# Sparse-attention key selection moved ahead of block 0's routing; masks added to the scores by TensorE

### What does this kernel compute?

```python
h = rmsnorm(x)*(1+sc1) + sh1;  proj = h @ w_in[l]      # hgrn2, attention, indexer, gates
def block(args):                                       # dsa_mix: 128 queries against 512 keys
    s = jnp.einsum('bqhd,bsd->bqhs', qib, k_idx)       # 8 index heads
    I = jnp.einsum('bqh,bqhs->bqs', wb, jax.nn.relu(s)) * idx_scale
    I = jnp.where(causal[None], I, -jnp.inf)
    _, sel = lax.top_k(I, topk)                        # 128 keys of at most 512
    sc = jnp.einsum('bqgrd,bqkgd->bqgrk', qg, kg) * att_scale
    sc = sc - slopes * dist                            # ALiBi, 8 heads
    p = jax.nn.softmax(jnp.where(valid, sc, -jnp.inf), axis=-1)
    o = jnp.einsum('bqgrk,bqkgd->bqgrd', p, vg)
merged = sigmoid(ga)*(ya @ w_a) + sigmoid(gb)*(yb @ w_b)
x = x + g1*(merged @ w_out)
h2 = rmsnorm(x)*(1+sc2) + sh2                          # then PEER: 8 heads x 16 experts per token
a = gelu(einsum('td,thkd->thk', h2, u[eidx]))          # rows of u and v are gathered
x = x + g2*einsum('thk,thkd->td', gates*a, v[eidx])
```

### Which lines change?

Three parts. First, the index projections move from beside block 0's routing to right behind the input projections, with their weights loaded into a slot of the weight ring; block 1's index scores are made beside the transposes of `ya`, its selection runs on VectorE between the heads of block 0, block 2's index scores are made there too and its selection runs in pieces in block 0's chain from `ya0` to the scores `sc0`; block 3's index scores are made beside the heads of block 2. Second, block 0's gathered rows get 13 slots in place of 10, block 0's scores, queries and other small tiles get new places, the dot product writes its unused products over the row that it reads, the quarters get new places in the order, and the routing of the later blocks' first heads is put between the last quarters. Third, TensorE adds the distances and masks to the scores: a second matmul into the same PSUM with the identity scaled by the head's slope; VectorE then only takes the maximum from PSUM, and ScalarE's exponential reads PSUM. The two gates that stood for the projections' place are the first two of the 16. Cut to its core:

```diff
-    RING0 = 10
+    RING0 = 13
...
+    for j in range(5):
+        plan(("idx_in", j), "A")
...
     FIRST_GATES = {1: ("ga0", 0), 3: ("ga0", 1), 5: ("gb0", 0), 7: ("gb0", 1)}
-    gates_left = [("ga", j) for j in range(KD)] + [("gb", j) for j in range(KD)]
-    BESIDE = {}
-    for b in range(NB):
-        BESIDE[b] = [gates_left.pop(0) for _ in range(4)]
-    assert not gates_left
-
+    INDEX_BESIDE = {0: 2, 2: 3}
     QUARTERS0 = 4 * PH
     V_LAG, ADD_LAG = 6, 7
-    TOPK_HOOK = {b: [4 + 6 * (b - 1) + n for n in range(4)] for b in LATER}
-    HEAD_HOOK = {b: {2: 8 + 6 * (b - 1), 5: 9 + 6 * (b - 1)} for b in LATER}
-    YA_HOOK, YB_HOOK = {3: 22, 7: 23}, {3: 24, 7: 25}
-    OUT_HOOK = [26, 27, 28, 29]
-    QUERY_HOOK = list(range(30, QUARTERS0 + ADD_LAG))
+    gates_left = [("ga", j) for j in range(KD)] + [("gb", j) for j in range(KD)]
+    GATES_FIRST = [gates_left.pop(0) for _ in range(2)]
+    quarters_left = list(range(QUARTERS0 + ADD_LAG))
+    BESIDE = {}
+
+    def beside(place, what):
+        BESIDE[place] = [("gate", gates_left.pop(0)) if c == "g" else ("quarter", quarters_left.pop(0)) for c in what]
+
+    beside("first", "qgqgqgqgqgqg")
+    for h in (2, 5):
+        beside(("head", 1, h), "gq")
+    beside("between", "gqgq")
+    for h in (2, 5):
+        beside(("head", 2, h), "q")
+    for n in range(4):
+        beside(("select", n), "gq")
+    for h in (1, 4, 7):
+        beside(("head", 3, h), "q")
+    for j in (3, 7):
+        beside(("ya", j), "q")
+    for j in (3, 7):
+        beside(("yb", j), "q")
+    for n in range(4):
+        beside(("out", n), "q")
+    QUERY_QUARTERS = list(quarters_left)
+    for j in (0, 1, 2, 3, 5, 7, 9, 11, 13):
+        beside(("query", j), "q")
+    beside(("query", 15), "q" * len(quarters_left))
+    assert not gates_left and not quarters_left
...
-    for b in LATER:
-        for h in range(IH):
-            plan(("I", b, h), "A")
-        for quarter, key in enumerate(BESIDE[b]):
-            plan(key, "A")
-            plan_hook(TOPK_HOOK[b][quarter])
-        plan_heads(b)
+    plan_beside("first")
+    plan_heads(1)
+    plan_beside("between")
+    plan_heads(2)
+    for n in range(4):
+        plan_beside(("select", n))
+    plan_heads(3)
...
-        I_t, wk, dm = VG[:, 0:512], VG[:, 512:1024], VG[:, 1024:1536]
+        wk = VG[:, 512:1024]
+        scores = {1: VG[:, 0:256], 2: VG[:, 1152:1536], 3: VG[:, 0:512]}
+        dm = {0: VG[:, 1024:1152], 1: scores[1], 2: scores[2], 3: scores[3]}
         rl = v3(VG, 2, 512, 1536)
-        zz = v3(VG, 2, 512, 2560)
+        slopes = v3(VG, AH, P, 2560)
...
-        h2T0, qyT0, skT0 = v3(VG, KD, P, 2048), v3(VG, 16, P), v3(T2, 16, P)
-        sc0 = v3(WR, 16, P, 4096)
+        h2T0, qyT0, skT0 = v3(XR, KD, P, 2048), v3(WR, 16, P, 14336), v3(T2, 16, P)
+        unread0 = WR[:, 14336:15360]
+        sc0 = [v3(SM, 4, P, 1024), yaT[:, :, 0:P], hT[:, 0:4, 0:P], hT[:, 4:8, 0:P]]
...
-            at = 6144 + number % RING0 * D
-            return WR[:, at:at + D]
+            slot = number % RING0
+            if slot == RING0 - 1:
+                return XR[:, 3 * D:4 * D]
+            return WR[:, 4 * D + slot * D:5 * D + slot * D]
...
+                    if number == 10:
+                        pool.wait_ge(filled, fills[("sc0", 3)] + 1)
...
-                act.wait_ge(z_ready, n + 1)
+                act.wait_ge(top_ready, n + 1)
                 if n >= 2:
                     act.wait_ge(filled, fills[("pT", (n - 2) // AH, (n - 2) % AH)] + 1)
-                nc.scalar.activation(pp[:, n % 2, 0:W], zz[:, n % 2, 0:W], ACT.Exp,
-                                     bias=st[:, 16 + n:17 + n], accum_out=st[:, 64 + n:65 + n]).then_inc(p_ready, 1)
+                k = fills[("S", b, h)]
+                nc.scalar.activation(pp[:, n % 2, 0:W], PS[:, k % BANKS, 0:W], ACT.Exp,
+                                     bias=st[:, 16 + n:17 + n], accum_out=st[:, 64 + n:65 + n]).then_inc(act_read, 1)
...
+            tile_loaded(pe, "idx")
+            for j in range(4):
+                half = slice(j % 2 * P, j % 2 * P + P)
+                done(product(("idx_in", j), [(w_index[j // 2][:, k, half], hT[:, k, P:SEQ]) for k in range(KD)], TG))
+            done(product(("idx_in", 4), [(w_index[2][:, k, :], hT[:, k, :]) for k in range(KD)]))
...
+            def index_scores(b, h):
+                s = slice((h % 2) * HD, (h % 2 + 1) * HD)
+                done(product(("I", b, h), [(iqT[s, h // 2, b * P:(b + 1) * P], ikT[s, 0:(b + 1) * P])], (b + 1) * P))
+
             def att_scores(b, h):
                 g, r = h // AR, h % AR
                 q = qT[g * HD:(g + 1) * HD, b * AR + r, :]
-                done(product(("S", b, h), [(q, kT[g * HD:(g + 1) * HD, 0:(b + 1) * P])], (b + 1) * P))
+                W = (b + 1) * P
+                ps = bank(("S", b, h))
+                nc.tensor.matmul(ps[:, 0:W], q, kT[g * HD:(g + 1) * HD, 0:W], start=True, stop=False)
+                if h == 0:
+                    if b == 0:
+                        pe.wait_ge(slopes_set, AH)
+                        pe.wait_ge(d_masked, 1)
+                    else:
+                        pe.wait_ge(d_ready, b)
+                done(nc.tensor.matmul(ps[:, 0:W], slopes[:, h, :], dm[b], start=False, stop=True))
...
+                if b == 0:
+                    fill_read(pe, ("idx_in", 4))
+                for h in (2 * b, 2 * b + 1):
+                    index_scores(1, h)
...
+            for h in range(AH):
+                V.tensor_scalar(slopes[:, h, :], ident[:, :], 2.0 ** (-8.0 * (h + 1) / AH), None, ALU.mult)\
+                 .then_inc(slopes_set, 1)
...
             def masked_scores(b, h):
 
-                W, n = (b + 1) * P, AH * b + h
-                ps = ready(("S", b, h))
-                if n >= 2:
-                    dve.wait_ge(p_ready, n - 1)
-                z = zz[:, n % 2, 0:W]
-                take(V.scalar_tensor_tensor(out=z, in0=dm[:, 0:W], scalar=2.0 ** (-8.0 * (h + 1) / AH),
-                                            in1=ps[:, 0:W], op0=ALU.mult, op1=ALU.add))
-                fill_read(dve, ("S", b, h))
-                V.tensor_reduce(st[:, 16 + n:17 + n], z, AX.X, ALU.max, negate=True).then_inc(z_ready, 1)
+                n = AH * b + h
+                V.tensor_reduce(st[:, 16 + n:17 + n], ready(("S", b, h))[:, 0:(b + 1) * P], AX.X, ALU.max,
+                                negate=True).then_inc(top_ready, 1)
+
+            def beside(place):
+                for kind, what in BESIDE.get(place, ()):
+                    if kind == "quarter":
+                        hook(what)
 
             def heads(b):
                 masked_scores(b, 0)
                 for h in range(AH):
                     if h + 1 < AH:
                         masked_scores(b, h + 1)
-                    if b and h in HEAD_HOOK[b]:
-                        hook(HEAD_HOOK[b][h])
+                    if b == 0:
+                        select(1, 2 * h, 2 * h + 2)
+                    if b in INDEX_BESIDE:
+                        add_index(INDEX_BESIDE[b], h)
+                    beside(("head", b, h))
                     if h:
                         head_out(b, h - 1, AH * b + h - 1)
                 head_out(b, AH - 1, AH * b + AH - 1)
 
+
+            index_number = [0]
+
+            def add_index(b, h):
+
+                n, W = index_number[0], (b + 1) * P
+                fill_read(dve, ("I", b, h))
+                weight = iw[:, b * IH + h:b * IH + h + 1]
+                if h == 0:
+                    V.tensor_scalar(scores[b], rl[:, n % 2, 0:W], weight, None, ALU.mult).then_inc(relu_used, 1)
+                else:
+                    V.scalar_tensor_tensor(out=scores[b], in0=rl[:, n % 2, 0:W], scalar=weight,
+                                           in1=scores[b], op0=ALU.mult, op1=ALU.add).then_inc(relu_used, 1)
+                index_number[0] += 1
+                dve.wait_ge(relu_used, n + 1)
+
+            def select(b, r0, r1):
+
+                W = (b + 1) * P
+                if r0 == 0:
+                    last = scores[b][:, b * P:(b + 1) * P]
+                    step(V.tensor_scalar(wk[:, 0:P], dist0[:, 0:P], 0.5, FUTURE, ALU.is_ge, ALU.mult))
+                    step(V.tensor_tensor(last, last, wk[:, 0:P], ALU.add))
+                for r in range(r0, r1):
+                    src = scores[b] if r == 0 else wk[:, 0:W]
+                    step(V.max(selw[:, 0:8], src))
+                    step(V.match_replace(wk[:, 0:W], selw[:, 0:8], src, TAKEN))
+                if r1 == TOPK // 8:
+                    step(V.tensor_scalar(wk[:, 0:W], wk[:, 0:W], 0.5 * (TAKEN + FUTURE), BARRED, ALU.is_ge, ALU.mult))
+                    V.scalar_tensor_tensor(out=dm[b], in0=dist0[:, 0:W], scalar=float(-b * P),
+                                           in1=wk[:, 0:W], op0=ALU.add, op1=ALU.add).then_inc(d_ready, 1)
...
+            for h in range(IH):
+                add_index(1, h)
```

(143 more changed lines are left out.)

148 lines of the change are left out of this document (74 added, 74 removed).

### Where does the old version spend its time?

One profiled execution on the slowest core, in us unless ns is written; L12 is line 12 of the kernel. 1 busy time (PEld: TensorE's weight loads), 2 busy tenths in 40 slices (PEclk: granted clock), 3 DMA queues, 4 the chain that ended last, 5 costly groups with the idle time before them and its releaser, 6 DMA issues.

```text
span 1919.0 us, 15334 instructions
## 1 busy us (share of the span) xinstructions
PE 1511.0 (79%) x4716; PEld 741.2 (39%) x4716; DVE 1277.1 (67%) x3113; ACT 425.3 (22%) x1045; POOL 765.0 (40%) x721
## 2 busy tenths in 40 slices
PE   5999889994638469988969777777877768777777
PEld 2544644852314145754624322222322223323332
DVE  5556322678777965844585777777777778777754
ACT  2214422122112031021132222222222222222211
POOL 0000000354455635744575444444544444444541
PEclk8999989996767769989979999989999998999999
DMA  9842235786576857989899999999999999999995
GB/s 360 304 163 86 88 110 205 276 316 229 209 310 222 329 195 313 399 317 344 312 402 420 421 421 422 420 423 421 422 421 421 422 420 411 415 422 421 414 418 239
DMA packets 121908, 637.19 MB, mean 332 GB/s; under 512 B 15457, under 2 KB 15585, under 8 KB 72161
## 3 DMA queue, kind: packets, MB, share of 16 engines
q0 software_dynamic: 96768, 536.91, 69.6%
q1 hardware_dynamic: 25058, 99.29, 13.7%
HBM read 634.06 MB, written 2.10 MB: 332 GB/s over the span
## 4 chain that ended last, share of the span: by engine, by line
PE 41%; DMA 34%; DVE 15%; issue 4%; POOL 4%; ACT 2%; SPq 1%; DVEq 0%; ACTq 0%; POOLq 0%
PE PS L1040 21%; DMA WR<-in_peer_uv,idx_now 17%; PE PS L1331 12%; DMA MODS<-in_peer_uv,idx_now 9%; DMA FQ<-in_peer_uv,idx_now 4%; DVE WR L1816 2%; PE PS L1161 2%; PE PS L1295 2%; DMA WR<-in_peer_u,AI 2%; POOL WR L672 1%; PE PS L1046 1%; POOL WR L650 1%; DVE VG L1722 1%; DVE selw L1721 1%; POOL WR L636 1%
## 5 line engine op out<-in xcount | busy, mean ns | idle before, releaser
L1331 PE MATMUL PS<-WR,SM 128*128 128x512 f32 x1056 | 497.0, 620 | 147.5 <-ACT SM L993 147.5
L1816 DVE CUSTOM_DVE_ANT_0 WR<-WR,HT 128x1024 f32<-128x1024 f32 x264 | 321.3, 1225 | 164.7 <-DMA WR<-in_peer_uv,idx_now 133.7
L672 POOL DMA_INDIRECT WR<-in_peer_uv,idx_now x232 | 266.2, 1147 | 300.9 <-PE PS L1331 284.5
L1331 PEld LDWEIGHTS PS<-WR,SM 128*128 128x128 f32 x1056 | 200.0, 196 | 442.4 <-issue 236.4
L636 POOL DMA_INDIRECT WR<-in_peer_u,AI x128 | 143.6, 1122 | 205.7 <-DVE onorm L1601 122.3
L650 POOL DMA_INDIRECT WR<-in_peer_v,idx_now x128 | 136.7, 1068 | 180.7 <-PE PS L1161 147.0
L1016 ACT ACTIVATE aw<-aw 128x2 f32<-128x2 f32 x177 | 36.0, 203 | 689.3 <-DVE aw L1816 689.3
L1040 PE MATMUL PS<-HT,WR 128*128 128x384 f32 (+1 forms) x448 | 162.0, 520 | 0.1
L1331 PE MATMUL PS<-FQ,SM 128*128 128x512 f32 x240 | 115.2, 625 | 33.0 <-ACT SM L993 33.0
L993 ACT ACTIVATE SM<-ident,aw 128x128 f32<-128x128 f32 x384 | 130.0, 386 | 32.7 <-DVE aw L1822 19.6
L1040 PE MATMUL PS<-WR,HT 128*128 128x512 f32 (+1 forms) x320 | 128.7, 562 | 0.0
(11 more groups left out here) (307 smaller groups left out, 2070.7 us busy)
## 6 DMA issues: line engine op xcount, KB each, us to landing
WR<-in_w_packed SPq DMA_DIRECT2D x30, 1024.0 KB, 7.6
WR<-in_w_in SPq DMA_DIRECT2D x4, 4096.0 KB, 13.8
XR<-in_w_ada SPq DMA_DIRECT2D x16, 1024.0 KB, 5.3
WR<-in_w_ada SPq DMA_DIRECT2D x4, 2048.0 KB, 13.2
WR<-in_w_out SPq DMA_DIRECT2D x1, 4096.0 KB, 13.1
WR<-in_peer_uv,idx_now POOLq DMA_INDIRECT x232, 18.6
WR<-in_w_in SPq DMA_DIRECT2D x1, 3072.0 KB, 12.6
WR<-in_peer_v,idx_now POOLq DMA_INDIRECT x160, 7.3
```

The costliest lines, as they stand in the source:

```text
L672: pool.indirect_dma_start(at, None, table[0], bass.IndirectOffsetOnAxis(ap=index, axis=0)).then_inc(arrived, 16)
L1331: last = nc.tensor.matmul(sums_of(head // PH)[:, h, :], diag[:, k, :], v[:, 512 * h:512 * h + 512], start=head % PH == 0 and k == 0, stop= ...
L1816: V.tensor_tensor_reduce(u, u, h2[:, head // PH, :], 1.0, 0.0, ALU.mult, ALU.add, products[:, k:k + 1]).then_inc(u_used, 1)
```

### How long did it take before?

| | |
|---|---|
| median of 3 runs | 1921.47 us (lowest 1915.85) |
| profiled execution, its time and its span | 1920.7 us, 1919.0 us |
| TensorE (PE) busy | 1511.0 us, 79% |
| VectorE (DVE) busy | 1277.1 us, 67% |
| GpSimd (POOL) busy | 765.0 us, 40% |
| ScalarE (ACT) busy | 425.3 us, 22% |
| DMA moved | 637.19 MB, mean 332 GB/s |
| chain that ended last, by engine | PE 41%, DMA 34%, DVE 15%, issue 4%, POOL 4% |

### What did the forecast say?

The last thousand microseconds were taken as bound by row gathers of blocks 1 to 3, the stage from 400 to 900 us as deciding. +20 - 29 + 20 - 70 - 15 = -74, 10 in hand: -64, 1857 us, range 1815 to 1898.

### Did it help?

Run time stayed within half a per cent, up by 0.33%.

The changed kernel takes 1926.03 us, median of 20 runs (1919.03 to 1932.25), against 1920.43 us of the kernel before; the ratio is 1.0033, with a 95% interval of 1.002 to 1.0046. That is 6 us slower, where 64 us faster was forecast. One of the 20 runs of the kernel before took 5205.11 us and stands outside the ratio, which compares fast runs; the others took 1913.73 to 1923.73 us. The profiled execution took 1932.25 us, with a span of 1930.4 us; it is the longest of the 20, 6 us above their median.

What follows compares the result with a forecast made beforehand.

Steps and rivals of the forecast that it cites:

- A later start of block 0's chain: The stage from 400 to 900 us starts about 20 us later, as index projections move ahead of 250 us.
- the middle stage: Stage from 400 to 900 us, nothing saturated, said to decide; terms -29, +20, -70 and -15 us, 10 kept in hand.
- What bounds the end: Last thousand microseconds: bound by row gathers of blocks 1 to 3, DMA share 1.01 from 1000 to 1800 us.
- It can only let it begin earlier.: Row gathers of blocks 1 to 3: the change leaves that work alone and can only start it earlier; no size given.
- The five index projections: Four query-index projections (21 us) and the key one (8 us) leave the stage from 400 to 900 us: 29 us less.
- + 10: 10 us kept in hand for gathers that now collide with weight loads.
- TensorE's idle time: From 400 to 750 us TensorE is idle 125 us, waiting for work queued on VectorE; 70 us to be recovered.
- the mask products: TensorE's added score products in the stage from 400 to 900 us: roughly 20 us more, estimated from 24 score products.
- a better clock: TensorE, at a mean granted clock of 0.77 from 400 to 750 us: 15 us recovered from a better clock.
- The rival named in the prediction: Denser order meets gathers and VectorE's serial dots; 20 us idle recovered, eaten by later start and mask products: about 1925 us.

Runs made afterwards that it cites:

- the other six kernels: Changed kernel with last quarters one per query, two per query, projections cut, one per query plus cut, or no mask products; kernel before with quarters spread: 1887.86 to 1959.45 us.

### Why was the prediction wrong?

**The main cause.** The last stage, some 990 us of gathers for token blocks 1 to 3 (the later blocks) at a DMA share of 1.01, starts when the later blocks' first gathers find free slots, and these are the slots of the last rows gathered for block 0, which goes ahead of the others. A slot is free when TensorE has added its row, and TensorE adds them in quarters, four rows at a time. The change put the last three quarters behind the scores of the last of 16 queries; before, the last quarter stood behind those of the ninth. TensorE reached the last query 35.5 us earlier (923.5 against 959.0 us), and the first gather still went out at 928.0 us against 923.7. With the last twelve quarters of the changed kernel packed onto the first eight queries and nothing else altered, it went out at 891.9 us and the kernel took 1894.81 us, 28 us less by the ratios to the kernel before (0.9886 against 1.0033). With only its last nine quarters spread in the same way, up to the last query, the kernel before lost 39 us (1959.45 us). So the 35.5 us that TensorE's order had gained were all given back at the handover from block 0's gathers to the later blocks'. The packing shows this for 28 us of the 70 between forecast and result. A later start of block 0's chain (39 us in place of 20) and a smaller gain in the middle stage (75 us in place of 84) are the next two terms.

**What bounds the end.** The prediction said that the last thousand microseconds are bound by gathers and are left alone. That held: from 1000 to 1800 us the DMA share is 1.01 in both, VectorE busy 592.7 and 592.4 us, and from the last of the later blocks' first 32 dot products to the end it is 945.5 us before and 947.4 after.

**"It can only let it begin earlier."** This is the step that failed. The prediction said this of the gathers of the last stage. It took the gain of TensorE's order as the gain of the gathers' start, and never asked which instruction lets the first gather go. The diff named it: a quarter at each of queries 0, 1, 2, 3, 5, 7, 9, 11, 13, and the rest at 15. From the last query's scores to the first later gather the kernel before has -35.3 us (923.7 - 959.0), the changed one +4.5 (928.0 - 923.5): a loss of 39.8 us which has no term in the sum.

**The start of block 0's chain, forecast 20 us later.** It is 39 us later: block 0's last router scores end at 406.6 us against 367.4. The five index projections are 27.7 us, forecast as 29, on a TensorE that has no gap to take them: before, it is busy for all of the 56.3 us from 150 us to the start of the recurrence. TensorE by start time, before and after. The first line is the last of the input projections before (it ends at 197.4 us), and after it is the five index projections that now stand behind them (196.2 to 223.9 us). Then come the transpose that begins the recurrence, L1046/L1089, and block 0's last router scores, L1247/L1315:

```profile
169.79 27.63 PE L1040 MATMUL PS<-WR,HT 128*128 128x512 f32 x64
...
206.31 0.60 PE L1046 MATMUL PS<-ident,T 128*128 128x128 f32 x4
...
365.37 2.01 PE L1247 MATMUL PS<-T,VG 128*128 128x128 f32 x16
```

```profile
196.23 27.67 PE L1083 MATMUL PS<-HT,WR 128*128 128x384 f32 x80
...
232.79 0.60 PE L1089 MATMUL PS<-ident,T 128*128 128x128 f32 x4
...
404.55 2.01 PE L1315 MATMUL PS<-T,WR 128*128 128x128 f32 x16
```

The recurrence begins 26.5 us later (232.8 against 206.3), so the 13 us in which TensorE was idle from 150 to 250 us lie behind this point and took up nothing: the 43.7 us from the start of the recurrence still have 12.4 us idle, 13.1 before. The other 13 us of the 39 come up behind this point, where index scores and the first selection now stand; which of them costs how much was not tried. The first softmax maximum of block 0 comes 30 us later (279 against 249), its last 36 (317 against 281). With seven eighths of the projections' products left out, the changed kernel took 1902.54 us, 25 us less by the ratios.

**The middle stage, forecast 84 us shorter** (-29 + 20 - 70 - 15 + 10). It was right in size: from block 0's last router scores to the last query's scores 591.6 us became 516.9, 74.7 less. TensorE's idle time in it fell from 138.7 to 79.7 us, 59 us where 70 were forecast. Its busy time fell by 15.7 us (452.9 to 437.2), although the mask products (27.4) take up what the index projections leave (27.7); a better clock was forecast to give 15, and the mean granted clock rose only from 0.85 to 0.87, so how much of it is the clock is not shown. That the idle time would come back was right too. TensorE's waits in this stage, of the kernel before (from 370 to 960 us), with the wait for the exponentials at the head:

```profile
PE PS L1046 <- ACT T L842: 96.0, 8, 21.2
```

The 96.0 us became 32.8 (410 to 930 us, after). By the Trainium skill, *Perfetto Trace Analysis*, section "Optimization Strategy", one finds the gaps on the engine that one optimizes and then the instruction that will raise the semaphore it waits for. The trace agrees for both stages, but the engine changes at the handover: in the middle stage the gaps on TensorE lead to VectorE and ScalarE, and from 880 us on the gap that counts is on GpSimd's queue (7.5 us before the gather at 928.0 us) and leads to TensorE's additions.

**The mask products, estimated at 20 us.** They measure 27.4 us of TensorE work, and no cost of theirs shows at the end: the changed kernel without them took 1922.3 us, ratio 1.0031 (1.0017 to 1.0045) against 1.0033 (1.002 to 1.0046) with them, though its first later gather went out 7 us earlier.

**The sum as it should have been**, from the two traces: +39.2 (start) - 74.7 (middle) + 39.8 (handover) = +4.3 us at the first later gather. From there to the end the spans are 995.3 us (1919.0 - 923.7) before and 1002.4 (1930.4 - 928.0) after, 7.1 more. So the profiled spans differ by 11.4 us, of which the medians confirm 6. Of these 7.1 us, 5.2 lie in the later blocks' first 32 gathers. The last of their dot products on VectorE, before and then after:

```profile
973.55 1.23 DVE L1816 CUSTOM_DVE_ANT_0 WR<-WR,HT 128x1024 f32<-128x1024 f32 x1
```

```profile
983.01 1.23 DVE L1882 CUSTOM_DVE_ANT_0 WR<-WR,HT 128x1024 f32<-128x1024 f32 x1 [0.89 <-DMA WR<-in_peer_u,idx_now]
```

From this point to the end of the span it is 945.5 us before and 947.4 after, and 943.5 to 947.1 in the profiles of the other six kernels. From the first gather to this point it is 49.8 us before and 55.0 after, and 56.0 in the kernel before with its last quarters spread. So the late quarters cost something behind the first gather too; how much of the changed kernel's 5.2 us every run has is not known, as its profiled run lay 6 us above the median.

**The rival named in the prediction**, about 1925 us, was that the gathers and dot products get in the way and only 20 us of idle time are recovered. It had the right time for a wrong reason: TensorE's idle time from 400 to 750 us fell by 60 us (125 to 65). That it came so close is luck.

What stays open: why the first 32 gathers take longer when they start late; and how much of the three parts of the change (early selection, 13 slots, masks on TensorE) stands behind the 74.7 us, since only the mask products' own cost was tried, and not the VectorE work that they replace. Also with the quarters packed and the projections as they are, 1894.81 us is 38 us above the forecast 1857; by the sum, the later start accounts for 19 of these (39 against 20), and the rest was not taken apart.

### What carries over to other kernels?

Find the instructions that release the first transfers of the bound stage and count your gain there, not at the end of the busiest engine's order. Look at more than the first transfer: with the changed kernel's last quarters at one per query the first gather went out 24.7 us earlier, but the second waited 7 us more for the last quarter, and the kernel gained 13 us. When work is reordered so that one stream gets ahead, look for what was hidden beneath the next stage and now stands in front of it: here the last six query projections ran under the gathers before, and after the change all sixteen ran ahead of them. Work moved to an earlier stage costs its full length if the engine has no gap at that very point; a busy share of 87% over 100 us says nothing about where the gaps lie, and here they all lay in its last 44 us.

### What did the hardware show that was not expected?

- The DMA engines stood half idle for want of a free slot, beside a TensorE at full clock: a share of 0.53 from 880 to 930 us at a granted clock of 1.00, with VectorE at 0.00 us. By the Trainium skill, *DMA: Bandwidth & Descriptors*, section "Anatomy of one DMA — SWDGE (gpsimd) path", DMA engines do not wait on semaphores; the wait is on the issuing sequencer before dispatch. The trace agrees: GpSimd's queue stood for 7.5 us before the gather at 928.0 us, and for 9.1 to 9.7 us before each of the three groups of gathers ahead of it (four, four and three), each time released by TensorE.
- From 930 to 980 us TensorE was idle and its mean granted clock was 0.54 of full speed, that is almost all of the time at the lower level, 1.2 GHz of 2.4; it had no work in that time. In the kernel before it was busy 30.8 us there at 0.83.
- The 32 first dot products of the later blocks took 51.8 us in the changed kernel (932.4 to 984.2 us) at a DMA share of 0.92 from 930 to 980 us, and 46.7 us before (928.1 to 974.8) at 1.01, with the same gathers into the same eight slots. Why was not tried. It is most of the difference between the two kernels that lies behind the first gather.
